# Quarters of the first three weight blocks in turn with the input's, and twelve unscaled blocks, in a two-layer kernel on one core

## The chip, the cores and the metric

The kernel runs on one core of a Trainium2 chip. The metric is the device time of one execution in microseconds (us), median of several runs. Engines are named as in the profile: PE is TensorE, DVE VectorE, ACT ScalarE, POOL GpSimd, SP SyncE, which here only issues loads and stores.

## The reference

Two transformer-like layers over 256 tokens of width 2048, in float32. The first steps of the first layer, the only ones that the change touches, are:

```python
h = rmsnorm(x, norm_attn[l])
(q_n, kc_n, vc_n, ...) = jnp.split(h @ w_in[l], split_at, axis=-1)
```

where `rmsnorm(x, g)` is `x * rsqrt(mean(x * x) + eps) * g`. Three attention branches, a gated merge, a convolutional feed-forward net and a second layer with four other attention branches follow. The output is a final norm of the sum.

## The kernel before

All matrices are stored on the host as 470 weight blocks of 128x2048 (1 MB each), which stream through a ring of four buffers, `raw`. A block holds 16 tiles of 128x128, one for each 128 rows of the input. Products are made to nearly float32 precision by splitting: ScalarE copies a block to a rounded high part `whi` (line 934), VectorE subtracts it from the block to the low part `wlo`, in place over `raw` (line 1372), and the input is held as high and low tiles. `mm2` makes one step of a block from two matmuls: `whi` on the high and low input side by side (128x512, line 487), and `wlo` on the high input (128x256, line 490). Sixteen steps make a block, 128 output columns for 256 tokens. `gemm_done` counts blocks finished; SP's `reload` waits for it and then loads four blocks on; ScalarE and VectorE convert three blocks ahead (`ahead`), in an order written out by hand among their other work.

The norm's factor 1/rms depends on the token alone, so it can be multiplied in after the matmul. The first blocks use that: `early(0, ...)` runs 8 blocks (`EARLY[0]`) with the input times the gain only, not yet scaled, and VectorE multiplies each result by `rstd` when it evacuates the bank (line 1496). Meanwhile the normalized input is made in four groups: VectorE scales (`normed`, line 1463), ScalarE copies the high part (`high`, line 986), VectorE makes the low part (`low`, line 1469), at the blocks that `NORM_AT`, `HIGH_AT` and `LOW_AT` name. Block 8 is the first on `HX`, the normalized input; it waits for `h_ready`.

Ahead of the first matmul: SP issues the gains, then the input `XT` in four quarters of 512 KB, with block 0 behind the first quarter, then constants, blocks 1 to 3, and more constants. VectorE multiplies the input by the gains into `arena` tiles (`with_gains`, line 1535), ScalarE copies the high part to `UX` (`early_high`, line 991), VectorE subtracts (`early_low`, line 1474). ScalarE also squares the input (line 1016); VectorE folds the squares (line 1456), TensorE sums them over the partitions (`norm_sums`, line 569) after block 2, ScalarE takes the root (line 980, after a table load) and VectorE the reciprocal (line 1451). A small matmul (line 593) between blocks 2 and 3 makes the bias rows, which ScalarE evacuates (line 1001) and POOL spreads by a chain of DMAs to `btile` (lines 386 to 395).

Of the kernel before, what the change touches and what calls it, by code (L numbers as in the profile page):

```python
# [127 lines left out]
def build(nc, wstream, xT_d, const_d, vec_d, tab_d, hot_d, out):  # L128
# [6 lines left out]
    with ExitStack() as ctx:  # L135
# [49 lines left out]
        XG = [A[:, 8:24, :], A[:, 72:88, :], GL[:, :].rearrange("p (k t) -> p k t", t=T), XT2]  # L185
# [46 lines left out]
        def halves(bank):  # L232
# [17 lines left out]
            at_s at_logit at_max at_exp at_p at_pt at_ptc at_o at_out  # L250
            df_sq df_ss df_rstd y_f y_h y_l out_done""".split()
# [3 lines left out]
        gate_in = [ctx.enter_context(nc.semaphore(f"gate_in{i}")) for i in range(3)]  # L255
        raw_in = [ctx.enter_context(nc.semaphore(f"raw_in{i}")) for i in range(RING)]
# [20 lines left out]
        def blocks(eng, n0, count, body, step=None, per=0):  # L277
# [59 lines left out]
        def _(sp):  # L337
# [40 lines left out]
        def _(pool):  # L378
# [60 lines left out]
            pool.wait_ge(s["nsa_logit"], HEADS)  # L439
# [7 lines left out]
            for k in range(3 * HEADS2):  # L447
# [8 lines left out]
                else:  # L456
                    pool.wait_ge(s["at_logit"], k - 1)
# [19 lines left out]
        def _(pe):  # L477
# [94 lines left out]
            def early(r, n0, began, count):  # L572

                for j in range(began, began + count):
# [4 lines left out]
                    for k in range(KT):  # L579
                        if r == 0 and j == 0 and k % 4 == 0:  # L580
                            pe.wait_ge(s["xg_l"], k // 4 + 1)
# [7 lines left out]
            early(0, 0, 0, 3)  # L589
# [4 lines left out]
            early(0, 0, 3, EARLY[0] - 3)  # L594
# [6 lines left out]
            pe.wait_ge(s["nsa_sq"], 1)  # L601
            for b in range(6):
                ins = pe.matmul(M[:, b, :], ones, SCR[:, b * 512:(b + 1) * 512], start=True, stop=True)
            ins.then_inc(s["nsa_ss"], 1)
# [1558 lines left out]
```

## Time and profile before

| | us |
|---|---|
| median of 3 runs | 2846.52 (2846.06 to 2847.59) |
| the profiled execution | 2853.03 |
| its span, first to last instruction | 2851.2 |
| TensorE busy (matmul) | 2808.6, 99% |
| VectorE busy | 1869.1, 66% |
| ScalarE busy | 1249.8, 44% |

The profile is of one execution. Busy time of TensorE is from modelled ends of pipelined matmuls, so it says where TensorE had nothing to do, not how well it ran. A wait is named after what ended it. Times in a timeline are us from the start of the span. The chain of work that ended last is 94% TensorE.

### The profile page before, as it was taken

The page shows a single profiled execution, that of the slowest core. Times are in us where ns is not written, and L with a number is a line of the kernel's source. Part 1 is how long each engine was busy: PE and PEld are TensorE (multiplying, and loading weights), DVE is VectorE, ACT ScalarE, POOL GpSimd, SP SyncE. Part 2 cuts the span into 40 slices and gives each one's busy share as a digit, 9 for nine tenths or more (in the row PEclk, how much of TensorE's full clock was granted, in tenths as well). Part 3 has the DMA queues.
Part 4 walks back from the last instruction along what each step waited for, and adds up shares of the span by engine and source line. Part 5 has one row for each costly group of instructions (what it writes and reads, how often), then busy time and mean ns, then how long its engine had stood idle before and what let it go on. Part 6 is the DMA issues. An engine that isn't in the chain of part 4 may idle for free.

```text
span 2851.2 us, 43666 instructions
## 1 busy us (share of the span) xinstructions
PE 2808.6 (99%) x17530; PEld 2503.8 (88%) x17530; DVE 1869.1 (66%) x1995; ACT 1249.8 (44%) x1159; POOL 63.6 (2%) x113
## 2 busy tenths in 40 slices
PE   7999999999999999999999999999999999999998
PEld 6888888888889988888888999988888888888996
DVE  8566555677566688877777445565555765657686
ACT  5354456633453445544444333433334343434442
POOL 0000000000000000000000000000000000000100
PEclk9999999999999999999999999999999999999999
DMA  6654434455446555545555555555554566555763
GB/s 245 226 205 161 159 140 162 171 180 187 160 177 248 207 209 190 192 179 189 186 183 191 210 197 186 194 180 188 186 183 165 180 203 209 186 199 194 266 230 133
DMA packets 94110, 544.20 MB, mean 191 GB/s; under 512 B 11149, under 2 KB 25614, under 8 KB 33584
## 3 DMA queue, kind: packets, MB, share of 16 engines
q1 hardware_dynamic: 84768, 511.01, 50.7%
q0 software_dynamic: 9232, 31.57, 3.1%
q8 instruction: 87, 1.43, 0.2%
q14 instruction: 23, 0.19, 0.0%
HBM read 523.57 MB, written 23.04 MB: 192 GB/s over the span
## 4 chain that ended last, share of the span: by engine, by line
PE 94%; DVE 2%; DMA 2%; ACT 1%; issue 1%; SPq 0%; DVEq 0%; POOLq 0%; ACTq 0%
PE gemm L487 46%; PE gemm L490 23%; PE mix L480 3%; PE mix L482 3%; PE mix L481 3%; PE gemm L482 2%; PE gemm L481 2%; PE gemm L480 2%; PE mix L487 2%; PE mix L490 1%; DMA arena<-gate_scratch 1%; PE mix L749 1%; PE mix L587 1%; DVE wlo L1372 0%; ACT whi L934 0%
## 5 line engine op out<-in xcount | busy, mean ns | idle before, releaser
L487 PE MATMUL gemm<-HX,whi 128*128 128x512 f32 x5600 | 1972.3, 399 | 4.1 <-DVE arena L1397 2.0
L490 PE MATMUL gemm<-HX,wlo 128*128 128x256 f32 x5600 | 1513.4, 280 | 0.0
L934 ACT ACTIVATE whi<-raw 128x2048 fp32r<-128x2048 f32 x470 | 898.5, 1913 | 1295.5 <-DMA raw<-wstream 1292.9
L1372 DVE TENSOR_TENSOR wlo<-raw,whi 128x2048 fp32r<-128x2048 f32 x470 | 1076.2, 2290 | 345.9 <-ACT whi L934 345.4
L487 PEld LDWEIGHTS gemm<-HX,whi 128*128 128x128 f32 x5600 | 1036.1, 188 | 233.2 <-issue 5.0
L490 PEld LDWEIGHTS gemm<-HX,wlo 128*128 128x128 f32 x5600 | 1057.5, 189 | 29.5 <-issue 0.7
L1397 DVE TENSOR_REDUCE arena<-gemm 128x256 f32<-128x512 f32 (+1 forms) x173 | 119.6, 692 | 310.4 <-PE gemm L487 309.8
L480 PE MATMUL mix<-ACTH,whi 128*128 (+1 forms) x528 | 149.4, 283 | 0.0
L481 PE MATMUL mix<-ACTL,whi 128*128 (+1 forms) x528 | 149.4, 283 | 0.0
L482 PE MATMUL mix<-ACTH,wlo 128*128 (+1 forms) x528 | 149.4, 283 | 0.0
L480 PE MATMUL gemm<-OH,whi 128*128 128x256 f32 x384 | 108.7, 283 | 0.0
L481 PE MATMUL gemm<-OL,whi 128*128 128x256 f32 x384 | 108.7, 283 | 0.0
L482 PE MATMUL gemm<-OH,wlo 128*128 128x256 f32 x384 | 108.7, 283 | 0.0
L487 PE MATMUL mix<-UX,whi 128*128 128x512 f32 x288 | 102.1, 399 | 1.2 <-DVE wlo L1372 1.2
L481 PEld LDWEIGHTS mix<-ACTL,whi 128*128 128x128 f32 x528 | 101.4, 192 | 0.0
L482 PEld LDWEIGHTS mix<-ACTH,wlo 128*128 128x128 f32 x528 | 101.4, 192 | 0.0
L480 PEld LDWEIGHTS mix<-ACTH,whi 128*128 128x128 f32 x528 | 101.4, 192 | 0.0
L487 PE MATMUL gemm<-UX,whi 128*128 128x512 f32 x224 | 81.4, 406 | 16.5 <-DVE wlo L1372 15.1
L1397 DVE TENSOR_REDUCE scratch<-gemm 128x256 f32<-128x512 f32 x48 | 33.2, 691 | 73.8 <-PE gemm L487 61.0
L1397 DVE TENSOR_REDUCE btile<-gemm 128x256 f32<-128x512 f32 x78 | 53.8, 690 | 38.3 <-PE gemm L487 37.7
L480 PE MATMUL mix<-YH,whi 128*128 128x256 f32 x256 | 73.5, 287 | 5.5 <-DVE arena L2014 5.5
L490 PE MATMUL mix<-UX,wlo 128*128 128x256 f32 x288 | 77.9, 281 | 0.0
(352 smaller groups left out, 2543.8 us busy)
## 6 DMA issues: line engine op xcount, KB each, us to landing
raw<-wstream SPq DMA_DIRECT2D x470, 1024.0 KB, 4.8
scratch<-gate_scratch POOLq DMA_DIRECT2D x12, 512.0 KB, 5.5
gate_scratch<-scratch SPq DMA_DIRECT2D x32, 128.0 KB, 4.6
GL<-gate_scratch POOLq DMA_DIRECT2D x8, 512.0 KB, 5.5
gate_scratch<-arena SPq DMA_DIRECT2D x32, 128.0 KB, 4.6
bias_scratch<-row_scratch POOLq DMA_DIRECT2D x21, 192.0 KB, 5.3
btile<-bias_scratch POOLq DMA_DIRECT2D x21, 128.0 KB, 2.4
XT<-xT SPq DMA_DIRECT2D x4, 512.0 KB, 9.3
```

The source lines that it names most:

```text
L480: pe.matmul(ps, whi[slot][:, w], mh, start=first, stop=False, **kw)
L481: pe.matmul(ps, whi[slot][:, w], ml, start=False, stop=False, **kw)
L482: return pe.matmul(ps, wlo[slot][:, w], mh, start=False, stop=last, **kw)
L487: return pe.matmul(bank.rearrange("p (c t) -> p c t", c=2), whi[slot][:, w], mx, start=first, stop=last)
L490: return pe.matmul(bank[:, 0:T], wlo[slot][:, w], mh, start=False, stop=False)
L587: return pe.transpose(ps, src, ident[p0:p0 + n, p0:p0 + n])
L749: ins = pe.matmul(M[:, i // 4, (i % 4) * P:(i % 4) * P + P], x, x, start=True, stop=True)
L934: f(whi[slot][:, :], raw[slot][:, :], ACT.Copy).then_inc(s["hi_ready"], 1)
L1372: tt(wlo[slot][:, :], raw[slot][:, :], whi[slot][:, :].bitcast(F32), ALU.subtract).then_inc(s["lo_ready"], 1)
L1397: return dve.tensor_reduce(dst, halves(bank), AX, ALU.add)
```

## The change

The three first blocks are loaded as quarters of 128x512 in turn with the input's quarters; ScalarE and VectorE convert them quarter by quarter, and the input tile by tile, with the gain taken in as ScalarE's scale (no `with_gains` any more). TensorE runs quarter 0 of blocks 0, 1 and 2, then quarter 1 of the three, and so on, in three banks. Block 3 is run alone, then the norm sums and the bias rows, then the other unscaled blocks up to 12. ScalarE's squares stand behind the copy of block 3; VectorE's folds behind the subtraction of block 3, and the subtractions of blocks 4 and 5 ahead of the reciprocal. The normalized input is made in place over `XT`, tile by tile, at later blocks. A good part of the diff renames semaphores so that the stages share counters (`att_*`, `head_*`); it is left out here.

```diff
-EARLY = (8, 16, 8)
-NORM_AT = ((1, 2, 3, 4), (2, 4, 6, 8), (1, 2, 3, 4))
-HIGH_AT = ((2, 3, 4, 5), (4, 6, 8, 10), (2, 3, 4, 5))
-LOW_AT = ((3, 4, 5, 6), (6, 8, 10, 12), (3, 4, 5, 6))
+EARLY = (12, 16, 8)
+NORM_AT = ((3, 5, 6, 8), (2, 4, 6, 8), (1, 2, 3, 4))
+HIGH_AT = ((4, 6, 7, 9), (4, 6, 8, 10), (2, 3, 4, 5))
+LOW_AT = ((5, 7, 8, 10), (6, 8, 10, 12), (3, 4, 5, 6))
...
-        XG = [A[:, 8:24, :], A[:, 72:88, :], GL[:, :].rearrange("p (k t) -> p k t", t=T), XT2]
+        XG = [XT, A[:, 72:88, :], GL[:, :].rearrange("p (k t) -> p k t", t=T), XT2]
...
+        def fourth(k):
+            return slice(k * 512, k * 512 + 512)
+        def piece_sem(n, k):
+            return raw_in[n] if k == 3 else piece_in[n][k]
+        def piece_done(name, n, k):
+            return (s[name + "_ready"], n + 1) if k == 3 else (s[name + "_piece"], 3 * k + n + 1)
+        def x_done(group, name, i):
+            return (s[group], i // 4 + 1) if i % 4 == 3 else (s[name], 3 * (i // 4) + i % 4 + 1)
...
             for k in range(4):
                 sp.dma_start(XT[:, 4 * k:4 * k + 4, :], xT_d[:, 4 * k:4 * k + 4, :]).then_inc(x_in[k], 16)
-                if k == 0:
-                    load(0, 0)
+                for n in range(3):
+                    sp.dma_start(raw[n][:, fourth(k)], wstream[n][:, fourth(k)]).then_inc(piece_sem(n, k), 16)
             sp.dma_start(cst[:, 0:C_ID], const_d[:, 0:C_ID]).then_inc(s["ones_in"], 16)
-            for n in range(1, RING):
-                load(n, n)
+            load(3, 3)
...
-            early(0, 0, 0, 3)
+            for q in range(4):
+                for n in range(3):
+                    pe.wait_ge(*piece_done("lo", n, q))
+                    for k in range(4 * q, 4 * q + 4):
+                        if n == 0:
+                            pe.wait_ge(*x_done("xg_l", "x_low", k))
+                        ins = mm2(early_bank(0, n), cols(k), UH[0][:, k, :], ux(0, k), n, k == 0, k == KT - 1)
+                    if q == 3:
+                        ins.then_inc(s["gemm_done"], 1)
+            early(0, 0, 3, 1)
             norm_sums(0)
...
-            early(0, 0, 3, EARLY[0] - 3)
+            early(0, 0, 4, EARLY[0] - 4)
...
                 for j in range(EARLY[r]):
-                    ahead(n0 + j, (n0 + j) % RING, (n0 + j) // RING)
-                    if j == 0:
+                    if r or j:
+                        ahead(n0 + j, (n0 + j) % RING, (n0 + j) // RING)
+                    if j == (2 if r == 0 else 0):
                         root(r)
-                    if r == 0 and j == 0:
+                    if r == 0 and j == 2:
...
+            def high_piece(n, q):
+                act.wait_ge(piece_sem(n, q), 16)
+                f(whi[n][:, fourth(q)], raw[n][:, fourth(q)], ACT.Copy).then_inc(piece_done("hi", n, q)[0], 1)
+            def x_high(i):
+                f(UH[0][:, i, :], XT[:, i, :], ACT.Identity, scale=gain(0, i)).then_inc(x_done("xg_h", "x_high", i)[0], 1)
+            act.wait_ge(s["gains_in"], 16)
+            for q in range(4):
+                act.wait_ge(x_in[q], 16)
+                x_high(4 * q)
+                x_high(4 * q + 1)
+                high_piece(0, q)
+                x_high(4 * q + 2)
+                x_high(4 * q + 3)
+                high_piece(1, q)
+                high_piece(2, q)
+            split(3, 3, 0)
             for k in range(4):
-                c = slice(4 * k, 4 * k + 4)
-                act.wait_ge(x_in[k], 16)
-                early_high(0, k + 1, c)
-                if k == 3:
-                    split(1, 1, 0)
-                f(SQ[0][:, c, :], XT[:, c, :], ACT.Square).then_inc(s["sq_ready"], 1)
-                if k == 0:
-                    split(0, 0, 0)
+                f(SQ[0][:, 4 * k:4 * k + 4, :], XT[:, 4 * k:4 * k + 4, :], ACT.Square).then_inc(s["sq_ready"], 1)
             act.wait_ge(s["ones_in"], 16)
-            split(2, 2, 0)
...
             def normed(r, k, sem):
                 c = slice(4 * k, 4 * k + 4)
+                if r == 0:
+                    for i in range(4 * k, 4 * k + 4):
+                        ins = stt(NM[0][:, i, :], XT[:, i, :], gain(0, i), rstd[:, :], ALU.mult, ALU.mult)
+                    ins.then_inc(sem, 1)
+                    return
...
             def early(r, n0, take):
+                ahead(n0, n0 % RING, n0 // RING)
                 if r == 0:
                     dve.wait_ge(s["sq_ready"], 4)
                     for i, a in enumerate((8, 4, 2, 1)):
                         fold(SQ[0], a, i + 1)
-                ahead(n0, n0 % RING, n0 // RING)
+                    for j in range(1, 3):
+                        ahead(j, j, 0)
...
-                    if j:
+                    if j > (2 if r == 0 else 0):
                         ahead(n0 + j, (n0 + j) % RING, (n0 + j) // RING)
...
-            with_gains(0)
-            early_low(0, 1, slice(0, 4))
-            with_gains(1)
-            split(0, 0, 0)
-            with_gains(2)
-            early_low(0, 2, slice(4, 8))
-            with_gains(3)
-            early_low(0, 3, slice(8, 12))
-            early_low(0, 4, slice(12, 16))
-            for n in range(1, AHEAD):
-                split(n, n, 0)
+            def low_piece(n, q):
+                dve.wait_ge(*piece_done("hi", n, q))
+                c = fourth(q)
+                tt(wlo[n][:, c], raw[n][:, c], whi[n][:, c].bitcast(F32), ALU.subtract).then_inc(piece_done("lo", n, q)[0], 1)
+            def x_low(i):
+                dve.wait_ge(*x_done("xg_h", "x_high", i))
+                stt(UL[0][:, i, :], XT[:, i, :], gain(0, i), UH[0][:, i, :].bitcast(F32), ALU.mult, ALU.subtract
+                    ).then_inc(x_done("xg_l", "x_low", i)[0], 1)
+            for q in range(4):
+                x_low(4 * q)
+                x_low(4 * q + 1)
+                low_piece(0, q)
+                x_low(4 * q + 2)
+                x_low(4 * q + 3)
+                low_piece(1, q)
+                low_piece(2, q)
             early(0, 0, None)
```

## Rows read from the trace of the kernel before

**Rows 1.** Waits of TensorE, whole run: us in total, times, longest.

```profile
PE gemm L487 <- DVE wlo L1372: 15.1, 2, 14.4
```

**Rows 2.** Timeline of TensorE, 14 to 36: start, us, instruction, idle before.

```profile
14.44 0.79 PE L487 MATMUL gemm<-UX,whi 128*128 128x512 f32 x1 [14.44 <-DVE wlo L1372]
...
15.24 0.63 PE L487 MATMUL gemm<-UX,whi 128*128 128x512 f32 x1
...
15.88 0.63 PE L487 MATMUL gemm<-UX,whi 128*128 128x512 f32 x1
...
18.87 0.30 PE L490 MATMUL gemm<-UX,wlo 128*128 128x256 f32 x1
...
22.96 0.50 PE L487 MATMUL gemm<-UX,whi 128*128 128x512 f32 x1 [0.66 <-DVE wlo L1372]
...
34.27 0.59 PE L569 MATMUL mix<-arena,cst 128*128 128x256 f32 x2
...
35.76 0.50 PE L487 MATMUL mix<-UX,whi 128*128 128x512 f32 x1
```

**Rows 3.** Timeline of VectorE and ScalarE, 6 to 13.

```profile
6.25 1.14 DVE L1535 TENSOR_SCALAR arena<-XT,vec 128x256 f32<-128x256 f32 x4 [6.25 <-DMA XT<-xT]
...
9.84 1.91 ACT L934 ACTIVATE whi<-raw 128x2048 fp32r<-128x2048 f32 x1 [0.35 <-DMA raw<-wstream]
11.04 1.14 DVE L1535 TENSOR_SCALAR arena<-XT,vec 128x256 f32<-128x256 f32 x4 [1.24 <-DMA XT<-xT]
12.10 2.28 DVE L1372 TENSOR_TENSOR wlo<-raw,whi 128x2048 fp32r<-128x2048 f32 x1
```

**Rows 4.** Timeline of SP, issues of the three later blocks.

```profile
4.94 1.73 SPq L339 DMA_DIRECT2D raw<-wstream  x3
```

**Rows 5.** DMA issues at 5.0, 6.2 and 22.4: KB, us to landing.

```profile
raw<-wstream SPq DMA_DIRECT2D x1, 1024.0 KB, 11.3
...
raw<-wstream SPq DMA_DIRECT2D x1, 1024.0 KB, 15.1
...
raw<-wstream SPq DMA_DIRECT2D x1, 1024.0 KB, 4.7
```

**Rows 6.** Groups by line and form: count, busy us, mean ns of one.

```profile
L1224 ACT ACTIVATE cbuf<-btile,vec 128x256 f32<-128x256 f32 x88 | 51.7, 588 | 36.9 <-DVE btile L1496 35.8 <-DVE btile L1397 1.2
...
L1209 ACT ACTIVATE UX<-arena 128x256 fp32r<-128x256 f32 x4 | 1.7, 418 | 7.8 <-DVE arena L1513 7.8
...
L1028 ACT ACTIVATE scratch<-arena 128x512 f32<-128x512 f32 x1 | 0.6, 614 | 0.0
...
L1914 DVE SCALAR_TENSOR_TENSOR scratch<-scratch,tm 128x256 f32<-128x256 f32 x15 | 7.2, 482 | 0.3
...
L1456 DVE TENSOR_TENSOR arena<-arena 128x512 f32<-128x512 f32 x2 | 1.4, 692 | 0.1
```

**Rows 7.** Timelines of ScalarE, then VectorE, 20 to 40.

```profile
20.48 1.04 ACT L1016 ACTIVATE arena<-XT 128x1024 f32<-128x1024 f32 x1
...
25.57 4.73 DVE L1456 TENSOR_TENSOR arena<-arena 128x2048 f32<-128x2048 f32 x4
...
35.40 1.75 DVE L1451 RECIPROCAL rstd<-rstd 128x256 f32<-128x256 f32 x1 [2.91 <-ACT rstd L980]
37.19 0.69 DVE L1397 TENSOR_REDUCE arena<-gemm 128x256 f32<-128x512 f32 x1
...
38.26 0.68 DVE L1397 TENSOR_REDUCE arena<-gemm 128x256 f32<-128x512 f32 x1
```

**Rows 8.** Timeline of TensorE, 2663 to 2668.

```profile
2663.46 0.55 PE L480 MATMUL mix<-YH,whi 128*128 128x256 f32 x1 [5.54 <-DVE arena L2014]
...
2667.44 0.37 PE L480 MATMUL mix<-YH,whi 128*128 128x256 f32 x1
```

**Rows 9.** Windows: us, busy time and count by engine, PEclk, DMA share, GB/s.

```profile
14.40:18.70 4.30, 4.26 (x13) 3.69 (x14) 4.30 (x10) 2.99 (x4) 0.00 (x0) 1.00 1.02 425
```

**Rows 10.** Timeline of POOL, the third load of a bias tile.

```profile
236.40 0.54 POOL L394 DMA_DIRECT2D btile<-bias_scratch  x1 [79.16 <-DVE sc L1611]
```

More of the change, by code:

```diff
@@ L255, in build @@
         gate_in = [ctx.enter_context(nc.semaphore(f"gate_in{i}")) for i in range(3)]
+        piece_in = [[ctx.enter_context(nc.semaphore(f"piece_in{n}{q}")) for q in range(3)] for n in range(3)]
         raw_in = [ctx.enter_context(nc.semaphore(f"raw_in{i}")) for i in range(RING)]
@@ L645, in _ @@
             advance(1)
-            pe.wait_ge(s["cmp_sq"], 1)
-            pe.matmul(M[:, 0, 0:30], ones, gl[:, 0:30], start=True, stop=True).then_inc(s["cmp_ss"], 1)
+            pe.wait_ge(s["head_sq"], 2)
+            pe.matmul(M[:, 0, 0:30], ones, gl[:, 0:30], start=True, stop=True).then_inc(s["head_ss"], 1)
             advance(1)
@@ L663, in nsa_scores @@
                 pe.matmul(M[:, 2, 0:N_CMP], q1, kc[:, g * 15:g * 15 + 15], start=True, stop=True)
-                pe.matmul(M[:, 2, 16:23], q0, kc[:, g * 15:g * 15 + 7], start=True, stop=True).then_inc(s["nsa_s"], 1)
+                pe.matmul(M[:, 2, 16:23], q0, kc[:, g * 15:g * 15 + 7], start=True, stop=True).then_inc(s["att_s"], 1)
             nsa_scores(0)
@@ L676, in _ @@
                 turn(M[0:N_CMP, 4, SEG:512], sc[:, 16:31])
-                turn(M[0:N_CMP, 5, SEG:512], sc[:, 0:15]).then_inc(s["nsa_pt"], 1)
+                turn(M[0:N_CMP, 5, SEG:512], sc[:, 0:15]).then_inc(s["att_pt"], 1)
                 if h + 1 < HEADS:
@@ L686, in _ @@
                     pe.matmul(M[:, 3, P:T], A[:, v, P:T], PT[:, b * SEG + T:(b + 1) * SEG], start=False, stop=False)
-                pe.matmul(M[:, 3, 0:T], vc[0:N_CMP, g * P:g * P + P], PC, start=False, stop=True).then_inc(s["nsa_o"], 1)
-            pe.wait_ge(s["nsa_out"], HEADS)
+                pe.matmul(M[:, 3, 0:T], vc[0:N_CMP, g * P:g * P + P], PC, start=False, stop=True).then_inc(s["att_o"], 1)
+            pe.wait_ge(s["att_out"], HEADS)
             for h in range(HEADS):
@@ L890, in _ @@
                 turn(M[:, 2, P:T], e[:, 0:P])
-                turn(M[:, 2, T:SEG], e[:, P:T]).then_inc(s["at_pt"], 1)
+                turn(M[:, 2, T:SEG], e[:, P:T]).then_inc(s["att_pt"], 1)
                 if i + 1 < 4 * HEADS2:
@@ L900, in _ @@
                 pe.matmul(M[:, 3, 0:T], v[:, 0:P], pt[:, 0:T], start=True, stop=False)
-                pe.matmul(M[:, 3, P:T], v[:, P:T], pt[:, T:SEG], start=False, stop=True).then_inc(s["at_o"], 1)
+                pe.matmul(M[:, 3, P:T], v[:, P:T], pt[:, T:SEG], start=False, stop=True).then_inc(s["att_o"], 1)
             advance(2)
-            pe.wait_ge(s["df_sq"], 1)
+            pe.wait_ge(s["head_sq"], 4)
             for b in range(2):
                 ins = pe.matmul(M[:, 4 + b, :], ones, SCR[:, b * 512:b * 512 + 512], start=True, stop=True)
-            ins.then_inc(s["df_ss"], 1)
+            ins.then_inc(s["head_ss"], 1)
             advance(B_Y2 - at[0])
@@ L1154, in _ @@
             me.hold()
-            f(tiles(36, 44), tiles(44, 52), ACT.Square).then_inc(s["hg_sq"], 1)
+            f(tiles(36, 44), tiles(44, 52), ACT.Square).then_inc(s["head_sq"], 1)
             advance(2)
-            act.wait_ge(s["hg_ss"], 1)
+            act.wait_ge(s["head_ss"], 3)
             me.mark(f(tiles(36, 44), M[:, 0:4, :].rearrange("p a b -> p (a b)"), ACT.Ln,
@@ L1161, in _ @@
             me.hold()
-            f(tiles(36, 44), tiles(36, 44), ACT.Exp, scale=-0.5).then_inc(s["hg_rstd"], 1)
+            f(tiles(36, 44), tiles(36, 44), ACT.Exp, scale=-0.5).then_inc(s["head_rstd"], 1)
             def operand(n):
@@ L1334, in _ @@
             advance(2)
[L1335 removed]
+            act.wait_ge(s["head_ss"], 4)
             f(SCR[:, 0:1024], M[:, 4:6, :].rearrange("p a b -> p (a b)"), ACT.Sqrt,
[L1338 removed]
+              bias=cst[:, C_EPS:C_EPS + 1], scale=1.0 / P).then_inc(s["head_rstd"], 1)
             advance(3)
@@ L1530, in _ @@
             dve.wait_ge(s["gains_in"], 16)
-            def with_gains(k):
-                dve.wait_ge(x_in[k], 16)
-                for i in range(4 * k, 4 * k + 4):
-                    ins = ts(XG[0][:, i, :], XT[:, i, :], gain(0, i), None, ALU.mult)
-                ins.then_inc(s["xg_ready"], 1)
-            with_gains(0)
-            early_low(0, 1, slice(0, 4))
-            with_gains(1)
-            split(0, 0, 0)
-            with_gains(2)
-            early_low(0, 2, slice(4, 8))
-            with_gains(3)
-            early_low(0, 3, slice(8, 12))
-            early_low(0, 4, slice(12, 16))
-            for n in range(1, AHEAD):
-                split(n, n, 0)
+            def low_piece(n, q):
[14 more added lines that the diff above has]
+                low_piece(2, q)
             early(0, 0, None)
```

131 lines of the change are left out of this document (64 added, 67 removed).

## The prediction, made from these rows alone

> **What bounds the kernel now.** I read the page first: TensorE is busy nearly the whole span, so only its few waits can be won. The waits of TensorE over the whole run come next: the longest entry by far is its wait for `wlo` at line 487, two waits that are 15.1 us together, the longest 14.4 [rows 1]. The reader is to see that this is the start: TensorE's timeline has its first matmul at 14.44 and a second wait of 0.66 at 22.96 [rows 2]. The other entries are 5.5 us and less, each of a stage of its own, so whatever TensorE gains at the start is kept to the end unless a new wait eats it.
>
> What holds the start is read from ScalarE, VectorE and the DMA landings. VectorE takes up the first quarter of `XT` at 6.25; ScalarE takes up block 0, a whole 1 MB load, at 9.84; VectorE subtracts it at 12.10, after four gains of the input's second quarter (11.04); 2.28 later TensorE starts [rows 3]. So 6 us pass between the landing of the input's first quarter and the end of a chain that converts 2048 columns at once behind other work. The second wait is of the same sort: `wlo` of block 1 stands behind the rest of the input.
>
> The first matmuls run at TensorE's lower clock: 128x512 ones take 0.63 and start 0.64 apart by pairs (15.24 and 15.88); the first short one behind them starts at 18.87 [rows 2]. Two full blocks then take 34.27 - 22.96 = 11.31, or 5.65 each, 0.353 per step of two matmuls. That is 1.2 GHz for some 4.2 us, then 2.4 GHz. (The granted clock of the windows view reads 1.00 there [rows 9]; I go by the durations.)
>
> **The change part by part.** *First matmul.* SP's order is now: first quarter of `XT`, quarters of blocks 0, 1, 2, then the same three times more. Nothing ahead of the first input quarter changes, so it lands at about 6.1, as now [rows 3]. A quarter block is 0.26 MB. Between 6.1 and 9.8 exactly block 0's 1.05 MB landed behind it, 0.28 MB per us, so the first piece lands at 7.0, the others of that round at 8.0 and 8.9. Later the stream is faster: block 1, issued at 4.94, landed 11.3 after that, at 16.2; block 3, issued last of the three, at about 6.2, landed 15.1 later, at 21.3 [rows 4, 5]; two loads in 5.1 us are 2.55 each, 0.41 MB per us. By bytes in the queue the second, third and fourth input quarters land at 10.4, 13.5 and 16.7, and the last piece of all at 18.6; block 3 at 21.3 as before, because the same bytes are ahead of it.
>
> ScalarE now scales with `Identity` and the gain. A 128x256 copy takes 0.418, an `Identity` with two vector operands 0.588 [rows 6]; this one has a single such operand, so 0.50, bounds 0.42 and 0.59. Two of them from 6.15 (each next starts 0.09 before the end of the last) end at 7.06; the piece of block 0, 128x512, takes 0.61 and ends at 7.7; VectorE's subtraction 0.69 [rows 6]; TensorE starts 0.06 behind, at 8.47. With the bounds of `Identity` and a piece that lands between 6.4 and 8.0 this is 7.9 to 9.4. The gain at the first matmul is 14.44 - 8.47 = 5.97.
>
> *The three blocks.* TensorE needs in turn pieces (0,0), (1,0), (2,0), (0,1) and so on, at the lower clock 4 x 0.64 = 2.56 each, at the upper 1.41. From 8.47 it wants (1,0) at 11.0, (2,0) at about 13.2, (0,1) at 14.7, and then one per 1.41. VectorE's own stream per round is four `x_low` at 0.48 and three pieces at 0.69 [rows 6], less overlaps 3.5; ScalarE's about 3.2; the DMA's 3.1 to 4.3. VectorE has (1,0) by 9.9, (2,0) by 10.5, (0,1) by 12.6, and the last piece at about 20.8, while TensorE wants that at 26.2. So neither the 0.66 wait nor another comes. Matmuls and their number are the same; twelve pieces and sixteen input tiles add semaphore waits on TensorE that are satisfied ahead, which I cost at nothing (bounds -0.1 and +0.5, sixteen waits of 0.03). The busy time of the three blocks is 7.81 + 11.31 = 19.1 now, so they end at 27.6 in place of 34.27: 6.7 earlier.
>
> *What is late next.* Block 3 needs `wlo` of block 3: its load lands at 21.3, ScalarE's 1.91 and VectorE's 2.28 [rows 3] make it 25.5, against 27.6. Its end is 33.25. Then norm sums and bias rows, 35.76 - 34.27 = 1.49 now [rows 2], need the four folds. ScalarE's squares, moved behind block 3's copy, run 23.1 to 27.0 (1.04 each [rows 7]), the folds take 4.73 [rows 7] and end at 31.7. Cover 1.5. Block 4 is due at 33.25 + 1.49 = 34.74. Its load waits for the end of block 0, which moves from 22.3 to 27.6 - 2 x 1.41 = 24.8, later than now though it is needed 6.7 earlier: issue at 25.0, landing after 4.7 [rows 5] at 29.7, ScalarE to 31.6, VectorE (behind the folds) from 31.7 to 34.05. Cover 0.7, the thinnest of all.
>
> Block 5's `wlo` ends at 36.4 against 40.4. On ScalarE the root now stands behind the copy of block 5 (34.1), with a table load that may take 1.8 before anyone waits for it, since VectorE's reciprocal of 1.75 comes behind block 5's `wlo`, 36.4 to 38.2. Four evacuations, 1.07 apart [rows 7], end at 42.5, then block 6's `wlo` at 44.7, due at 46.0. Cover 1.3. From there VectorE has per 5.65 us: evacuation 1.07, `wlo` 2.2, and in four of the blocks a scaled input (four of 0.48) and a low part, half as long as a `wlo`, 3.0 together: at most 6.3, on four blocks, and 3.3 on the rest, so its lead grows. The last low half comes at about 78.6; block 12, the first that uses it, is due at 34.74 + 8 x 5.65 = 79.9 and wants that quarter 4 us later.
>
> *The four more unscaled blocks* cost VectorE a 128x256 multiplication each, under 0.5 by [rows 6], within those 1.07; none is on TensorE's path. POOL is passed by the bias rows: their evacuation comes at about 36.3, as now, and when POOL has spread them and loaded the first tiles it waits 79.16 for VectorE to use one [rows 10]; 6.7 less cover there is no loss. Renamed counters and the twelve issues on SP (0.58 each [rows 4], 9.3 for sixteen, all behind data that takes longer) cost nothing.
>
> Sum: 5.97 + 0.66 + some 0.05 = 6.7 us off the profiled span of 2851.2, which gives 2844.5. That execution took 2853.03 as a whole, 6.5 above the median of 2846.52; the saving is an absolute one, so the median goes to 2846.5 - 6.7 = 2839.8.
>
> **The rivals.** *Given back at blocks 4 to 6.* If block 4's load lands 6.5 us after its issue in place of 4.7, or squares and folds come 2 later, TensorE waits 1 to 3 us where the cover is 0.7. For it: the load starts 2.5 later and is wanted 6.7 sooner. Against: the queue is empty by then. 2841 to 2844, taken as 2842.
>
> *A longer slow stretch.* TensorE's other cold start in this trace, after a wait of 5.54, runs slow from 2663.46 to about 2667.5, 4.0 us [rows 8]; the first one lasts 4.2. If it were twice that here, 4.2 more at half speed lose 2.1: 2841.9. The Trainium skill (TensorE: Matmul & The Clock Gate, What's actually happening) says that the point at which the clock rises depends on where the first matmul happens to fall; by that rule it is no constant, while the two rows differ by 0.2.
>
> *The pieces don't come in turn.* If the first round lands only with the next ones, at 11.5, TensorE starts at 13 and 2 us are left: 2845. Against: the input's first quarter landed 3.7 before block 0, which was issued right behind it.
>
> *TensorE runs dry and stays at 1.2 GHz.* 48 steps x 0.64 = 30.7 from 8.47 end at 39.2, 4.9 later than now: 2851.4. It needs gaps through the whole stretch; but at the lower clock TensorE takes 2.56 per piece and gets one per 1.2.
>
> *Slower: the small loads.* Place: SP's queue, ahead of block 2's last piece. A load alone takes 4.7 to land, one in the stream 2.55 [rows 4, 5]; if each of the fifteen DMAs behind the first paid the difference of 2.15, the last piece would land at 18.6 + 32 = 51, and TensorE end the three blocks at 54: 2866. It decides once the last piece lands behind 31.5, 0.86 more for each DMA. Against it: the input's second quarter, 0.52 MB, landed 1.2 behind block 0 [rows 3], 0.43 MB per us, and the stretch with whole blocks alone shows 425 GB/s [rows 9]. The Trainium skill (DMA: Bandwidth & Descriptors, Measured) has the rule to batch DMAs to 1 MiB or more for 75% of the peak, which speaks against cutting blocks in four; by it this rival would be the likely one, but the rows have a load of half that size at the rate of whole blocks.
>
> **How the numbers follow.** Forecast 2839.8 with its own bounds (first matmul 7.9 to 9.4, waits to 0.5): 2839.2 to 2841.2, and a run-to-run spread of 0.5 at either side: 0.66. Given back: 0.13. Longer slow stretch: 0.09. Not in turn: 0.05. Dry: 0.03. Small loads: 0.04. What can be told from no change is 0.2%, 5.7 us, so 2840.8: the forecast lies 1.0 below it, and about a tenth of its own chance lies above. Faster 0.60, slower 0.06 (small loads and two thirds of dry), the rest 0.34. The range takes in the forecast, the return at blocks 4 to 6 and the longer slow stretch, 0.88 in all: 2838.4 to 2844.5.
>
> **What would show it.** First matmul at 8.5 (7.9 to 9.4); slow matmuls for 4 us behind it; no wait at line 487 up to block 3, whose first matmul starts at 27.6; `wlo` of block 4 ready shortly before 34.7 and of block 6 before 46.0; block 12 at 79.9 in place of 35.76 + 9 x 5.65 = 86.6. Wrong it would be by a wait on `wlo` in the list of TensorE's waits between 30 and 50, by slow matmuls behind 13, or by a last piece that lands long after 18.6.

## The result, and the profile after

The changed kernel takes 2840.5 us (median of 9 runs, 2839.1 to 2847.2), the kernel before 2847.0 beside it (9 runs, 2846.1 to 2853.0). The ratio is 0.9975, interval [0.9967, 0.9984]: faster by 6.5 us, between 4.6 and 9.4 by that interval. Forecast were 6.7 us and 2839.8. The profiled execution took 2840.54 with a span of 2838.6.

TensorE's waits in the first 120 us of the kernel after (us in total, times, longest) answer to [rows 1]:

```profile
PE gemm L503 <- DVE wlo L1576: 8.6, 1, 8.6
PE gemm L503 <- DVE wlo L1406: 0.7, 1, 0.7
```

One wait of 8.6 has taken the place of two that were 15.1 together, and there is a new small one, on line 1406. TensorE's timeline of the kernel after, from the first matmul to block 12 (start, us, instruction, idle before), answers to [rows 2]:

```profile
8.55 0.80 PE L503 MATMUL gemm<-UX,whi 128*128 128x512 f32 x1 [8.55 <-DVE wlo L1576]
...
9.36 0.63 PE L503 MATMUL gemm<-UX,whi 128*128 128x512 f32 x1
...
12.35 0.36 PE L506 MATMUL gemm<-UX,wlo 128*128 128x256 f32 x1
12.54 0.40 PE L503 MATMUL gemm<-UX,whi 128*128 128x512 f32 x1
...
33.03 0.59 PE L585 MATMUL mix<-arena,cst 128*128 128x256 f32 x2
...
34.52 0.50 PE L503 MATMUL mix<-UX,whi 128*128 128x512 f32 x1
...
46.77 0.50 PE L503 MATMUL gemm<-UX,whi 128*128 128x512 f32 x1 [0.69 <-DVE wlo L1406]
...
80.69 0.40 PE L503 MATMUL gemm<-HX,whi 128*128 128x512 f32 x1
```

The reader sees the first matmul at 8.55 (14.44 before), slow matmuls to about 12.5, the norm sums at 33.03 behind four blocks, block 4 at 34.52, and block 6 (46.77) behind the new wait. The first matmul on `HX`, at 80.69, is the start of block 12. The prediction reckons that work at 35.76 + 9 x 5.65 = 86.6 before. TensorE's timeline of the kernel before has it 0.4 later:

```profile
86.75 0.63 PE L487 MATMUL gemm<-HX,whi 128*128 128x512 f32 x2
```

The first of these two is the last step of block 11; the second, 0.23 behind it, begins block 12 at 86.98. So 6.3 us are saved by then. This start of block 12 is the measure of the start in all that follows, since the rest of the run varies by more than what is tested.

ScalarE's timeline of the kernel after, then VectorE's, in a fence each, answer to [rows 3] and [rows 7]:

```profile
5.90 0.91 ACT L1039 ACTIVATE UX<-XT,vec 128x256 fp32r<-128x256 f32 x2 [3.87 <-DMA XT<-xT]
7.14 0.63 ACT L1036 ACTIVATE whi<-raw 128x512 fp32r<-128x512 f32 x1 [0.34 <-DMA raw<-wstream]
...
21.39 1.92 ACT L957 ACTIVATE whi<-raw 128x2048 fp32r<-128x2048 f32 x1 [1.47 <-DMA raw<-wstream]
...
34.25 1.92 ACT L957 ACTIVATE whi<-raw 128x2048 fp32r<-128x2048 f32 x1 [2.51 <-DMA raw<-wstream]
```

```profile
7.81 0.69 DVE L1576 TENSOR_TENSOR wlo<-raw,whi 128x512 fp32r<-128x512 f32 x1 [0.40 <-ACT whi L1036]
...
19.61 1.29 DVE L1576 TENSOR_TENSOR wlo<-raw,whi 128x512 fp32r<-128x512 f32 x2
23.34 2.29 DVE L1406 TENSOR_TENSOR wlo<-raw,whi 128x2048 fp32r<-128x2048 f32 x1 [2.44 <-ACT whi L957]
27.13 4.74 DVE L1490 TENSOR_TENSOR arena<-arena 128x2048 f32<-128x2048 f32 x4 [1.50 <-ACT arena L1053]
31.79 2.28 DVE L1406 TENSOR_TENSOR wlo<-raw,whi 128x2048 fp32r<-128x2048 f32 x1
36.20 2.29 DVE L1406 TENSOR_TENSOR wlo<-raw,whi 128x2048 fp32r<-128x2048 f32 x1 [2.13 <-ACT whi L957]
38.41 1.75 DVE L1485 RECIPROCAL rstd<-rstd 128x256 f32<-128x256 f32 x1
...
44.44 2.28 DVE L1406 TENSOR_TENSOR wlo<-raw,whi 128x2048 fp32r<-128x2048 f32 x1
```

The last three rows are the new wait: block 5's `wlo` starts at 36.20 because ScalarE had to wait for its load (34.25), the reciprocal and four evacuations follow, and block 6's `wlo` comes at 44.44 and ends at 46.72, when TensorE has been without work since about 46.1. The loads behind that, as DMA issues of the kernel after at 24.9, 26.3 and 27.7 (KB, us from issue to landing), answer to the last of [rows 5]:

```profile
raw<-wstream SPq DMA_DIRECT2D x1, 1024.0 KB, 4.8
...
raw<-wstream SPq DMA_DIRECT2D x1, 1024.0 KB, 7.9
...
raw<-wstream SPq DMA_DIRECT2D x1, 1024.0 KB, 8.9
```

TensorE now finishes its first three blocks within 2.8 us, so three buffers come free and three loads are issued in that time; they land at 29.7, 34.2 and 36.6. The second takes long because the loads behind it share the queue. From 29.7 to 34.2 the DMA engines moved 373 GB/s, or 1.68 MB, more than the 1.05 MB of block 5 (window in us, then busy time and count of TensorE, weight loads, VectorE, ScalarE and POOL, granted clock, DMA share, GB/s):

```profile
29.70:34.20 4.50, 4.50 (x24) 3.18 (x22) 4.30 (x4) 1.92 (x1) 0.00 (x0) 1.00 0.97 373
```

The two profiled spans differ by 2851.2 - 2838.6 = 12.6, twice the 6.3. Most of the surplus is the wait at [rows 8], 5.5 before and 0.9 after, with the slow stretch behind it before. I don't count it for the change: of the profiles of the edited kernels one (experiment 7) lists that wait, with 2.3, and the others don't. How often it falls in the kernel before is not known, as there is one profile of it.

### The profile page after: what moved, and what is told of

Same layout as the page of the kernel before. It is cut to its first block, busy times and chain, and to the rows that moved or that the text cites. A ratio compares the mean times of both kernels' runs of the same rounds, so it can differ in the third digit from the quotient of the medians.

```text
span 2838.6 us, 43685 instructions
## 1 busy us (share of the span) xinstructions
PE 2806.6 (99%) x17530; PEld 2501.9 (88%) x17530; DVE 1870.0 (66%) x2016; ACT 1253.7 (44%) x1180; POOL 63.8 (2%) x113
## 4 chain that ended last, share of the span: by engine, by line
PE 94%; DVE 2%; DMA 2%; ACT 1%; issue 1%; DVEq 0%; SPq 0%; POOLq 0%
PE gemm L503 46%; PE gemm L506 23%; PE mix L496 3%; PE mix L497 3%; PE mix L498 3%; PE gemm L498 2%; PE gemm L496 2%; PE gemm L497 2%; PE mix L503 2%; PE mix L506 1%; PE mix L772 1%; DMA raw<-wstream 1%; DMA arena<-gate_scratch 1%; PE mix L601 1%; DVE wlo L1406 1%
## 5 line engine op out<-in xcount | busy, mean ns | idle before, releaser
L503 PE MATMUL gemm<-HX,whi 128*128 128x512 f32 x5536 | 1950.1, 399 | 3.9 <-DVE arena L1431 1.9
L506 PE MATMUL gemm<-HX,wlo 128*128 128x256 f32 x5536 | 1496.1, 280 | 0.0
L503 PEld LDWEIGHTS gemm<-HX,whi 128*128 128x128 f32 x5536 | 1024.5, 188 | 230.6 <-issue 4.9
L506 PEld LDWEIGHTS gemm<-HX,wlo 128*128 128x128 f32 x5536 | 1045.4, 189 | 29.1 <-issue 0.7
L503 PE MATMUL mix<-UX,whi 128*128 128x512 f32 x352 | 124.3, 398 | 1.2 <-DVE wlo L1406 1.2
L506 PE MATMUL mix<-UX,wlo 128*128 128x256 f32 x352 | 95.2, 281 | 0.0
L503 PEld LDWEIGHTS mix<-UX,whi 128*128 128x128 f32 x352 | 65.2, 188 | 16.5 <-DVE wlo L1406 2.4
L1431 DVE TENSOR_REDUCE btile<-gemm 128x256 f32<-128x512 f32 x78 | 53.8, 690 | 36.9 <-PE gemm L503 36.6
```

Source lines behind the costliest of these rows:

```text
L503: return pe.matmul(bank.rearrange("p (c t) -> p c t", c=2), whi[slot][:, w], mx, start=first, stop=last)
L506: return pe.matmul(bank[:, 0:T], wlo[slot][:, w], mh, start=False, stop=False)
L1431: return dve.tensor_reduce(dst, halves(bank), AX, ALU.add)
```

## The experiments

All kernels are edits of the changed kernel and do its whole work. Times are medians; "before" is the kernel before on the same chip.

**1. TensorE by blocks.** Loads and conversions stay in quarters; TensorE takes the three blocks one after the other.

```diff
-            for q in range(4):
-                for n in range(3):
+            for n in range(3):
+                for q in range(4):
```

> The changed kernel, but TensorE goes through block 0 whole, then block 1, then block 2; loads, conversions and their order stay. Theory (the gain needs both the early first piece and TensorE's order by quarters): the first matmul stays at 8.5, but TensorE then waits for each next piece of block 0, whose last one VectorE finishes at about 18.8; so the three blocks end at 18.8 + 1.4 + 2 x 5.65 = 31.5 in place of 27.4, and the kernel takes 4 us more than the changed one, 2844 to 2845; more, up to 2847, if the waits keep TensorE at its lower clock. Rival (only the time of the first matmul counts, since the pieces come faster than TensorE works): no wait behind the first, 2840.5.

Measured: 2845.19 against 2847.7, ratio 0.9992 [0.9983, 1.0001]. Block 12 starts at 84.09, 3.4 later than after the change. TensorE's timeline of this kernel:

```profile
8.35 0.80 PE L503 MATMUL gemm<-UX,whi 128*128 128x512 f32 x1 [8.35 <-DVE wlo L1576]
...
12.01 0.79 PE L503 MATMUL gemm<-UX,whi 128*128 128x512 f32 x1 [0.73 <-DVE wlo L1576]
...
15.40 0.80 PE L503 MATMUL gemm<-UX,whi 128*128 128x512 f32 x1 [0.46 <-DVE wlo L1576]
```

The early first matmul is kept, but a quarter of block 0 is there only every 3.4 us and is used up in 2.6; with a third wait at 18.8 the waits are 2.0 together. With these gaps the slow matmuls also last to about 16.9 in place of 12.5, eleven steps of 128x512 in place of six. At the norm sums the loss is 4.2 (37.26 against 33.03); 0.8 of it comes back, as block 6 has no wait here. So the order of TensorE by quarters carries 3.4 of the 6.3 at block 12.

This run also shows where the new wait comes from. Block 5's load is issued at about 26.4, as after the change, but 5.6 behind block 4's. The DMA issue at 26.4 of this kernel (KB, us to landing) has 5.2 where the kernel after has 7.9:

```profile
raw<-wstream SPq DMA_DIRECT2D x1, 1024.0 KB, 5.2
```

**2. Whole loads again.** Conversions and TensorE stay in quarters; SP loads block 0 behind the first input quarter and blocks 1 to 3 at the end, as before the change.

```diff
...
-                for n in range(3):
-                    sp.dma_start(raw[n][:, fourth(k)], wstream[n][:, fourth(k)]).then_inc(piece_sem(n, k), 16)
+                if k == 0:
+                    load(0, 0)
...
-            load(3, 3)
+            for n in range(1, RING):
+                load(n, n)
```

> The changed kernel with the loads of before: block 0 whole behind the first quarter of the input, blocks 1 to 3 behind the rest; all conversions and TensorE's order stay by quarters. Theory (the order of bytes in the queue makes the early start): block 0 lands at 9.8, so the first matmul comes at about 11.2, and the next piece TensorE wants, of block 1, lands only at 16.2 and of block 2 at 18.8; the rounds then run at VectorE's pace of 3.2 and the three blocks end at 30 to 32, block 3 is converted behind them, and with the squares and folds behind that the gain of 6 us is lost: 2845 to 2849. Rival (the finer conversions make the gain, the loads matter little): first matmul 11.2, 2.7 us lost: 2843.

Measured: 2848.89 against 2847.7, ratio 1.0005 [0.9996, 1.0014]; block 12 at 87.94, 7.25 later. TensorE's timeline of this kernel:

```profile
11.09 0.79 PE L504 MATMUL gemm<-UX,whi 128*128 128x512 f32 x1 [11.09 <-DVE wlo L1577]
...
17.57 0.80 PE L504 MATMUL gemm<-UX,whi 128*128 128x512 f32 x1 [3.55 <-DVE wlo L1577]
...
20.93 0.43 PE L504 MATMUL mix<-UX,whi 128*128 128x512 f32 x1
```

The finer conversion alone brings the first matmul from 14.44 to 11.09, and then TensorE has used up what is there and stands for 3.55, with five more slow steps behind it. 2.54 + 3.55 are most of the 7.25. Without the order of the loads the other parts are worth nothing.

**3. Eight unscaled blocks.** The change's twelve are set back to eight, with the scaled input needed four blocks sooner.

```diff
-EARLY = (12, 16, 8)
-NORM_AT = ((3, 5, 6, 8), (2, 4, 6, 8), (1, 2, 3, 4))
-HIGH_AT = ((4, 6, 7, 9), (4, 6, 8, 10), (2, 3, 4, 5))
-LOW_AT = ((5, 7, 8, 10), (6, 8, 10, 12), (3, 4, 5, 6))
+EARLY = (8, 16, 8)
+NORM_AT = ((3, 4, 5, 6), (2, 4, 6, 8), (1, 2, 3, 4))
+HIGH_AT = ((4, 5, 6, 7), (4, 6, 8, 10), (2, 3, 4, 5))
+LOW_AT = ((4, 5, 6, 7), (6, 8, 10, 12), (3, 4, 5, 6))
```

> The changed kernel with 8 unscaled blocks in place of 12, and the normalized input made at blocks 3 to 6, its high part at 4 to 7, its low part at 4 to 7. Theory (the earlier start takes away the time in which VectorE makes the normalized input, and the four more unscaled blocks give it back): TensorE reaches block 8 at about 58, while VectorE finishes the third quarter of the low part at about 64.6 and the fourth at 70.6, so TensorE waits some 8 us inside block 8 on h_ready, and the kernel takes 2848 to 2849, no better than before. Rival (the four blocks are only more work for VectorE and change nothing): no wait in block 8, 2840.5.

Measured: 2851.49 against 2847.7, ratio 1.0014 [1.0005, 1.0023], 11.0 above the changed kernel's 2840.5. TensorE's timeline around block 8 of this kernel:

```profile
60.88 0.77 PE L503 MATMUL gemm<-HX,whi 128*128 128x512 f32 x1 [2.99 <-issue]
...
63.58 0.57 PE L503 MATMUL gemm<-HX,whi 128*128 128x512 f32 x1
...
70.16 0.50 PE L503 MATMUL gemm<-HX,whi 128*128 128x512 f32 x1 [3.41 <-DVE HX L1508]
...
74.27 0.39 PE L503 MATMUL gemm<-HX,whi 128*128 128x512 f32 x1
```

VectorE cannot make the scaled input that fast: TensorE waits 2.99 for an evacuation that VectorE ends at 60.8, and 3.41 for the last low half. Behind each the clock is down for some 3 us; the windows of this kernel (us, busy and count of TensorE, weight loads, VectorE, ScalarE and POOL, granted clock, DMA share, GB/s) show it:

```profile
60.90:63.50 2.60, 2.60 (x8) 2.21 (x9) 2.60 (x2) 1.71 (x1) 0.00 (x0) 0.50 0.67 280
...
71.00:74.00 3.00, 3.00 (x11) 2.61 (x10) 1.26 (x2) 0.00 (x0) 0.52 (x1) 0.50 0.45 73
```

The granted clock is 0.50 there, 1.2 GHz, and costs about 1.3 each time (3 us of steps at 0.64 that take 0.35 otherwise). Waits of 6.4 and 2.6 of clock make 9 of the 11; the other 2 are not accounted for. The longer unscaled stretch is therefore no extra of the change: without it the earlier start turned into a loss, with this placing of the scaled input, the only one that was run.

**4. Pieces of 128 KB.** Each of the twelve pieces comes as two loads.

```diff
...
-                    sp.dma_start(raw[n][:, fourth(k)], wstream[n][:, fourth(k)]).then_inc(piece_sem(n, k), 16)
+                    for e in range(2):
+                        c = slice(k * 512 + e * 256, k * 512 + e * 256 + 256)
+                        sp.dma_start(raw[n][:, c], wstream[n][:, c]).then_inc(raw_in[n] if k == 3 and e else piece_in[n][k], 16)
...
```

> The changed kernel with each of the twelve quarter loads as two of 128 KB, 24 in all. Theory (loads queued one behind the other flow at the rate of the bytes): the same bytes land at the same times, the last one at 18.6 to 19.5 (SP's 28 issues at 0.47 to 0.6 end at about 16, just ahead of the data), the first matmul stays at 8.5 and the time at 2840.5, within 0.7. Rival (small loads pay a price each): the changed kernel would already pay it twelve times; twelve loads more at the 2.15 us between a load alone and one in the stream make 26 us, the last piece lands at 44 and the kernel takes over 2855. The Trainium skill (DMA: Bandwidth & Descriptors, Measured) has the rule to batch loads to 1 MiB or more, which is on the rival's side.

Measured: 2841.22 against 2847.7, ratio 0.9977 [0.9966, 0.9988]; first matmul at 8.85, block 12 at 80.66. ScalarE's timeline at the last two pieces, of the kernel after and then of this kernel:

```profile
18.78 1.14 ACT L1036 ACTIVATE whi<-raw 128x512 fp32r<-128x512 f32 x2
```

```profile
19.93 1.14 ACT L1040 ACTIVATE whi<-raw 128x512 fp32r<-128x512 f32 x2
```

The pieces come 1.15 later here, 0.1 for each added load, and from 10 to 19 us the DMA engines move 354 GB/s, where the kernel after has 405. Not all of the 1.15 need be the loads': with loads of 256 KB the same row starts at 19.47 in experiment 10 and at 19.78 in experiment 3. At block 12 nothing of it is left. The price of a small load in a filled queue is far from the 2.15 that the slower rival assumed.

**5. Block 6's subtraction sooner.** VectorE makes `wlo` of block 6 behind the first of the four evacuations, not behind the fourth.

```diff
-                    if j > (2 if r == 0 else 0):
+                    if r == 0 and j == 0:
+                        ahead(3, 3, 0)
+                    if j > (3 if r == 0 else 0):
```

> The changed kernel, with VectorE's subtraction of block 6 moved from behind the evacuation of block 3 to behind that of block 0. Theory (the 0.69 us wait of TensorE at block 6, 46.08 to 46.77 in the changed kernel, comes from the three evacuations in front of that subtraction): ScalarE's copy of block 6 ends at 40.2, VectorE subtracts from 41.3 to 43.6, TensorE goes on at 46.1 without a wait, and the time falls by 0.7 to 2839.8. Rival (another block then comes late in its place, block 7 being due at 51.7 with evacuations 1 to 3 and the scaled input now between): the wait moves to block 7 and the time stays at 2840.5.

Measured: 2840.29 against 2849.44, ratio 0.9965 [0.9952, 0.9978]; block 12 at 80.49. VectorE's timeline of this kernel, then TensorE's:

```profile
41.16 2.28 DVE L1406 TENSOR_TENSOR wlo<-raw,whi 128x2048 fp32r<-128x2048 f32 x1
```

```profile
13.53 0.41 PE L506 MATMUL gemm<-UX,wlo 128*128 128x256 f32 x1
...
46.57 0.40 PE L503 MATMUL gemm<-UX,whi 128*128 128x512 f32 x1
```

`wlo` ends at 43.44, 3.3 sooner than in the kernel after: VectorE's order sets when it is there. Block 6 starts at 46.57 with no wait, but it is also due later, because the slow matmuls last until 13.7 in this execution, 1.2 longer than in the kernel after's. So only 0.2 comes out at block 12. The time cannot be told from the changed kernel's.

**6. A warm TensorE.** 22 added matmuls on a tile of ones, ahead of the first quarter; nothing reads their sum.

```diff
...
+            pe.wait_ge(s["warm_set"], 1)
+            for i in range(22):
+                pe.matmul(M[:, 5, :], warm[:, 0:P], warm[:, :], start=True, stop=True)
...
+            dve.memset(warm[:, :].bitcast(F32), 1.0).then_inc(s["warm_set"], 1)
```

> The changed kernel with 22 matmuls of 128x512 on a tile of ones ahead of the first piece, into a bank that is overwritten later; VectorE sets the tile first. Theory (TensorE starts at its lower clock because it did nothing before, and the six slow steps cost 6 x (0.64 - 0.353) = 1.7 us): the added matmuls run from about 1 us on, the first 4 us of them slow, and end before 8.5; the first step on data then takes 0.35, the three blocks end at 25.7 in place of 27.4, and block 4 to 6 are wanted 1.7 earlier, at which VectorE's late subtraction of block 6 takes part of it back (ready at 46.7 in the changed kernel whatever TensorE does, at best 1.7 earlier with the loads): 2838.8 to 2840.5. Rival (the lower clock at the start has nothing to do with what TensorE did before): the steps from 8.5 to 12.5 stay at 0.64 and the time at 2840.5.

Measured: 2840.37 against 2849.44, ratio 0.9973 [0.9962, 0.9984]; block 12 at 79.79. TensorE's timeline of this kernel:

```profile
1.47 7.73 PE L607 MATMUL mix<-warm 128*128 128x512 f32 x22 [1.47 <-DVE warm L1576]
9.03 0.39 PE L505 MATMUL gemm<-UX,whi 128*128 128x512 f32 x1
...
32.35 0.67 PE L587 MATMUL mix<-arena,cst 128*128 128x256 f32 x2 [0.41 <-DVE arena L1495]
...
34.46 0.50 PE L505 MATMUL mix<-UX,whi 128*128 128x512 f32 x1 [0.47 <-DVE wlo L1411]
```

No data step is slow any more, so the slow steps hung on what TensorE did before them, as the theory has it. But the added matmuls, which are too many by 0.5, delay the first data step to 9.03. What is won by 32.35 is spent on two waits: for the folds and for block 4's `wlo`, behind each other on VectorE. Block 4 starts only 0.06 before its start in the kernel after; block 12 is 0.9 earlier because block 6 has no wait here.

**7. The first input quarter in halves.** Piece (0,0) is loaded between the two halves.

```diff
...
-                sp.dma_start(XT[:, 4 * k:4 * k + 4, :], xT_d[:, 4 * k:4 * k + 4, :]).then_inc(x_in[k], 16)
-                for n in range(3):
+                if k == 0:
+                    sp.dma_start(XT[:, 0:2, :], xT_d[:, 0:2, :]).then_inc(s["x_first"], 16)
+                    sp.dma_start(raw[0][:, fourth(0)], wstream[0][:, fourth(0)]).then_inc(piece_sem(0, 0), 16)
+                    sp.dma_start(XT[:, 2:4, :], xT_d[:, 2:4, :]).then_inc(x_in[0], 16)
+                else:
+                    sp.dma_start(XT[:, 4 * k:4 * k + 4, :], xT_d[:, 4 * k:4 * k + 4, :]).then_inc(x_in[k], 16)
+                for n in range(0 if k else 1, 3):
...
```

> The changed kernel with the first quarter of the input in two loads, and the first quarter of block 0 between them. Theory (the first matmul waits for the last byte of the first input quarter and of the first piece, 0.79 MB): it then waits for 0.52 MB, the first piece lands some 0.9 earlier at about 6.2, the first matmul comes at 7.6 and the three blocks end 0.9 earlier at 26.5; block 6's late subtraction may take it back: 2839.6 to 2840.5. Rival (the first bytes are bound by the delay from issue to landing, not by their number): the first matmul stays at 8.4 to 8.6 and the time at 2840.5.

Measured: 2843.1 against 2849.44, ratio 0.9974 [0.9962, 0.9986]; block 12 at 80.41. TensorE's timeline of this kernel:

```profile
7.09 0.79 PE L508 MATMUL gemm<-UX,whi 128*128 128x512 f32 x1 [7.09 <-DVE wlo L1583]
...
9.61 0.41 PE L511 MATMUL gemm<-UX,wlo 128*128 128x256 f32 x1
...
26.74 0.50 PE L508 MATMUL mix<-UX,whi 128*128 128x512 f32 x1 [0.61 <-DVE wlo L1413]
...
33.07 0.67 PE L590 MATMUL mix<-arena,cst 128*128 128x256 f32 x2 [0.41 <-DVE arena L1497]
...
35.18 0.50 PE L508 MATMUL mix<-UX,whi 128*128 128x512 f32 x1 [0.47 <-DVE wlo L1413]
```

The first matmul comes 1.46 sooner and the slow matmuls end sooner, yet the norm sums start at 33.07, where the kernel after has 33.03. From block 3 on the start is bound by a row of work: block 3's copy, the squares, the folds and block 4's `wlo`, one behind the other. The row begins when block 3's load lands, for which ScalarE waits 1.47 us here as in the kernel after; its copy starts at 22.45 here and at 21.39 there. No experiment moves that load, so what an earlier landing would bring is not shown.

**8. Three edits together.** Experiments 5, 6 (with 18 matmuls) and 7 in one kernel.

```diff
...
+            for i in range(18):
+                pe.matmul(M[:, 5, :], warm[:, 0:P], warm[:, :], start=True, stop=True)
...
```

> All three: block 6's subtraction earlier, 18 matmuls ahead of the first piece, and the first input quarter in two loads. Theory (the three act on different terms, the wait at block 6 of 0.7, the slow steps of 1.7, the first bytes of 0.9): first matmul at 7.6, steps of 0.353 from there, the three blocks end at 24.7 where the pieces come in time (the last one is ready at about 20.7), no wait at block 6, and 2837.3. Rival (blocks 3 to 5, whose loads and squares do not move, become late): block 3 is converted at 25.6 and the folds end at 31.9, so TensorE waits at block 3 for 0.9 and before the norm sums for 0.5 to 1.5, and half of it is lost: 2838.8.

Measured: 2839.45 against 2849.44, ratio 0.9966 [0.9953, 0.9979]; first data step at 8.11, as the 18 matmuls last until then though its `wlo` is ready at 7.65; waits of 0.61 at block 3, 0.41 at the norm sums and 0.47 at block 4, block 12 at 80.14. The same row takes back what the start gives.

**9. One square sooner.** To 5 and 6 (19 matmuls) comes an edit of that row of work: ScalarE makes the first of the four squares ahead of block 3's copy, in the time in which it waits for that block's load (1.47 in the kernel after).

```diff
...
-            split(3, 3, 0)
             for k in range(4):
+                if k == 1:
+                    split(3, 3, 0)
                 f(SQ[0][:, 4 * k:4 * k + 4, :], XT[:, 4 * k:4 * k + 4, :], ACT.Square).then_inc(s["sq_ready"], 1)
...
```

> The changed kernel with 19 matmuls ahead of the first piece, block 6's subtraction behind the evacuation of block 0, and the first of the four squares ahead of block 3's copy. Theory (with the slow steps gone the next to end last is the chain of block 3's landing at 21.4, copy, four squares, four folds, then block 4's subtraction; one square fits into the 1.47 us in which ScalarE waits for block 3, which moves folds and subtraction 0.95 earlier): first matmul 8.5, no slow step, three blocks end at 25.5, folds end at 31.0 ahead of the norm sums, block 4 starts at 33.0 to 33.4, block 12 some 1.7 us earlier than in the changed kernel, 2838.8. Rival (block 4's load, which waits for the end of block 0, is as late as the folds): TensorE still waits 0.5 or more at block 4 or 5, and less than 1 us is left: 2839.7 or more.

Measured: 2839.37 (6 runs, 2838.9 to 2840.4) against 2848.01, ratio 0.9970 [0.9958, 0.9982]. TensorE's timeline of this kernel:

```profile
26.41 0.50 PE L505 MATMUL mix<-UX,whi 128*128 128x512 f32 x1 [0.59 <-DVE wlo L1412]
...
32.07 0.59 PE L587 MATMUL mix<-arena,cst 128*128 128x256 f32 x2
...
33.90 0.50 PE L505 MATMUL mix<-UX,whi 128*128 128x512 f32 x1 [0.27 <-DVE wlo L1412]
...
79.23 0.40 PE L505 MATMUL gemm<-HX,whi 128*128 128x512 f32 x1
```

The wait for the folds is gone and block 12 starts at 79.23, 1.46 sooner than in the kernel after: the first edit that moves it by more than one, and it is on the row that begins with block 3. In experiment 8 block 3's copy starts at nearly the same time (22.08, here 22.12), but the folds start at 27.82 there and at 26.91 here, and block 4 starts 0.91 sooner here.

**10. The changed kernel once more**, on the same chip as 9, with no edit.

> The changed kernel once more, beside the next one on the same chip. Nothing is different, so both theories expect its own time, 2840 to 2841, first matmul at 8.4 to 8.6, a wait of 0.4 to 0.7 somewhere in blocks 4 to 6.

Measured: 2841.82 against 2848.01, ratio 0.9977 [0.9968, 0.9987]. Kernel 9 has the lower median by 2.4 and the two intervals overlap; that it beats the kernel before is shown, that it beats the changed one is not more than likely. TensorE's timeline of this execution:

```profile
13.71 0.41 PE L506 MATMUL gemm<-UX,wlo 128*128 128x256 f32 x1
```

The slow matmuls last from 8.64 to 13.9 here, everything behind them is later (block 4 at 35.05), and block 6 has no wait in the list: it starts at 46.62, just behind its `wlo` (46.56). Block 12 starts at 80.64. So the longer slow stretch and the wait at block 6 are paid from the same cover, one or the other.

## Why the forecast came near, point by point

- *First matmul*: 8.47 forecast, 8.55 measured. The links hold too: the first input tile is taken up at 5.90 (6.15), two `Identity` take 0.91 (0.50 each, less the overlap), the piece's copy starts at 7.14 (7.06). But what ended last there was the landing of the piece, for which ScalarE waited 0.34, and not the two tiles, as in the forecast. (The "6 us" between the input's landing and TensorE's start before are 14.44 - 6.25 = 8.2 by the rows; the sum doesn't use them.)
- *The three blocks*: their end, by block 3 of 5.65 ahead of the norm sums, is 33.03 - 5.65 = 27.38 (27.6 forecast). The 0.2 comes from the slow stretch: six slow 128x512 matmuls here, seven before. No wait lies in it; the last piece's `wlo` ends at 20.9 (20.8).
- *Orders*: experiments 1 and 2 show that load order and TensorE's order are needed together (7.25 and 3.4 at block 12 of 6.3). The forecast summed them as one. The finer conversions were not taken away by themselves.
- *Block 3, folds, block 4*: `wlo` of block 3 ends at 25.6 (25.5), the folds at 31.87 (31.7), `wlo` of block 4 at 34.07 (34.05), block 4 starts at 34.52 (34.74). The covers of 0.7 to 2 were as thin as forecast: 0.45 at block 4.
- *The step that failed*: "Block 5's `wlo` ends at 36.4" and with it "Cover 1.3" at block 6. The term that was mis-sized is the landing of block 5's load. It stands in the prediction only as "the copy of block 5 (34.1)": less 1.91 for the copy this is a landing at 32.2, which fits 2.55 behind block 4's at 29.7, the prediction's price of a load in the stream. It landed at 34.2, 4.5 behind block 4's. Three loads are issued within 2.8 us and share the queue; issued 5.6 behind block 4's, in experiment 1, the same load took 5.2 in place of 7.9. `wlo` of block 5 ends at 38.49, 2.1 late, block 6's at 46.72, 2.0 late, and the cover of 1.3 became a wait of 0.69, which with the restart behind it costs 0.95 (block 6 starts at 46.77, due at 34.52 + 11.30 = 45.82). That is the rival "given back at blocks 4 to 6", in small, and by another load than the one it named.
- *Sum*: forecast 79.9 for block 12, measured 80.69: 0.2 gained at the three blocks, 0.95 lost at block 6. Saved are 6.3 there, and 6.5 in the medians, whose interval holds both this and the forecast of 6.7. That the saving came so near is in part luck: of the 0.8 by which block 12 came late, half was made up because it stood at 86.98 before, 0.4 later than the 86.6 of the prediction.
- *A longer slow stretch*: this rival exists as a spread of 2.7 to 5.3 us between executions (below); the kernel after's profiled one lies in the middle, at 4.0. (The one before is 18.87 - 14.44 = 4.4 by [rows 2], not the 4.2 of the prediction.)
- *Small loads*, *not in turn*, *dry*: experiment 4 and the profile after show none of them. For the small loads the Trainium skill (DMA: Bandwidth & Descriptors, Measured) wants 1 MiB or more for 75% of the peak. Here the loads of 256 KB ran at 405 GB/s from 10 to 19 us and those of 128 KB at 354, where [rows 9] has 425 for whole blocks, so for loads queued behind each other the measurement decides against it.
- *The four more unscaled blocks* "cost nothing" held, as no wait is listed from block 7 to block 12; what their absence costs, 11 us, was not in the forecast, nor was that two of those waits let the clock fall.

## What to carry to other kernels

At a cold start, cut loads, conversions and the consumer's order to the same pieces: all three were worth 6.3 us here, without the consumer's order 2.9 were left, without the order of the loads nothing. Then look for the next row of work that sets the end; here it was the landing of block 3 with the conversions behind it, and a start 1.46 sooner or a full clock from the first data step bought 0.3 to 0.9 us, until one square of 1 us was moved out of that row. When a change lets several buffers come free at once, don't take the landing time of a lone load, or the rate of a full queue, for the second and third.

## What the runs showed of the hardware that was not expected

- Loads of 1 MB issued 1.4 us apart landed 4.8, 7.9 and 8.9 us after their issue. One issued 5.6 behind the load before it landed after 5.2 (experiment 1).
- The slow matmuls at the start last between 2.7 us (7.09 to 9.8 in experiment 7) and 5.3 (experiment 10), and 8.5 with gaps of 0.5 to 0.7 in them (experiment 1). Their 128x512 matmuls take 0.63 and start 0.64 apart, as those of experiment 3 do where the granted clock reads 0.50, 1.2 GHz. (At the start the windows view itself reads 1.00, as at [rows 9].) Two executions of the same kernel have 4.0 and 5.3, so the forecast's view of two rows that differ by 0.2 was too narrow. The Trainium skill (TensorE: Matmul & The Clock Gate, What's actually happening) lets the point of the rise depend on where the first matmul falls and vary by 0.5 us either way; that it varies agrees, but the spread measured here is larger.
- At full clock waits of 0.3 to 0.9 left it up; waits of 2.29 (experiment 7, at 2655), 2.99 and 3.41 were followed by stretches with a granted clock of 0.50.
- A wait costs more than its listed length: 0.95 for the 0.69 at block 6. The list counts from the modelled end of the matmul before (46.09), where the next could have started at about 45.94, and the first two matmuls behind the wait start 0.34 apart in place of 0.24.
